# Copying the turned attention probabilities out of PSUM with two engines instead of one, in a two-layer decoder trunk

### Which function is being tuned?

```python
# NSA, one branch (the selected and the window branch are alike at this length)
logits = jnp.einsum('bgrqd,bgkd->bgrqk', q_b, k_b) * scale + bias_w
p = masked_softmax(logits, mask)
o = jnp.einsum('bgrqk,bgkd->bgrqd', p.astype(v_b.dtype), v_b)
...
# FoX
decay = cum_b[..., None] - cum[:, :, None, :]
logits = jnp.einsum('bhqd,bhkd->bhqk', q_b, k).astype(jnp.float32) * scale + decay
p = masked_softmax(logits, mask)
o = jnp.einsum('bhqk,bhkd->bhqd', p.astype(v.dtype), v)
...
return o @ w_out        # 16 heads of 64, then the output projection
```

### Which lines change?

VectorE copies the first head's half (384 columns) of the turned probabilities, ScalarE the second head's, each with a semaphore of its own; TensorE waits for both before it overwrites the banks and before the value products. ScalarE's copy stands first in each iteration, ahead of the heads copy, the exponentials and the weight splits. In NSA, the copy of later compressed probabilities out of the same banks waits for ScalarE's copy.

```diff
+        probT_second = sem("probT_second")
...
                 def heads_hi(k):
                     act.wait_ge(heads_mm, n0 + per * (k + 1))
                     nc.scalar.activation(xhi[:, k, :], ps[:, OB + k % 2, 0:S], ACT.Copy).then_inc(ohi_ready, 1)
+
+                def second_T(n):
+                    act.wait_ge(probT_mm, n + 1)
+                    if n >= 2:
+                        act.wait_ge(heads_mm, n - 1)
+                    nc.scalar.activation(probT[:, n % 2, 1], ps[:, GB + 1, 0:SCORES], ACT.Copy).then_inc(probT_second, 1)
                 for i in range(EARLY_STAGES[kind], N + LAG + 2):
+                    if LAG <= i < N + LAG:
+                        second_T(n0 + i - LAG)
                     if i >= LAG + 2 and (i - LAG - 1) % per == 0:
                         heads_hi((i - LAG - 1) // per - 1)
                     if i < N:
...
                     dve.wait_ge(probT_mm, n + 1)
                     if n >= 2:
                         dve.wait_ge(heads_mm, n - 1)
-                    nc.vector.tensor_copy(probT[:, b], ps[:, GB:GB + 2, 0:SCORES]).then_inc(probT_ready, 1)
+                    nc.vector.tensor_copy(probT[:, b, 0], ps[:, GB, 0:SCORES]).then_inc(probT_ready, 1)
...
                         dve.wait_ge(probcT_mm, g)
-                        dve.wait_ge(probT_mm, g + 5)
+                        dve.wait_ge(probT_second, g + 5)
...
                     if n >= 1:
                         pe.wait_ge(probT_ready, n)
+                        pe.wait_ge(probT_second, n)
...
                 def heads(n):
                     b = n % 2
                     pe.wait_ge(probT_ready, n + 1)
+                    pe.wait_ge(probT_second, n + 1)
```

### What did one profiled run look like?

One profiled execution on the slowest core, in us unless ns is written; L12 is line 12 of the kernel. 1 busy time (PEld: TensorE's weight loads), 2 busy tenths in 40 slices (PEclk: granted clock), 3 DMA queues, 4 the chain that ended last, 5 costly groups with the idle time before them and its releaser, 6 DMA issues.

```text
span 1026.3 us, 14374 instructions
## 1 busy us (share of the span) xinstructions
PE 1011.2 (99%) x5979; PEld 867.0 (84%) x5979; DVE 641.2 (62%) x777; ACT 518.9 (51%) x712; POOL 109.3 (11%) x210
## 2 busy tenths in 40 slices
PE   8999999998999999999999999999999999999997
PEld 7888888897756898888889888888988689888886
DVE  5756555746696765656576655556648776655654
ACT  5544544644465554444565454445546565454442
POOL 0000000312153300000020000001103320000000
PEclk9999999999999999999999999999999999999999
DMA  9757765578203265655556555655675336655551
GB/s 268 250 203 256 237 221 203 164 225 276 94 1 110 97 219 192 202 175 196 194 175 209 202 188 181 204 180 189 206 248 166 120 104 206 204 178 192 204 173 75
DMA packets 138376, 189.58 MB, mean 185 GB/s; under 512 B 7394, under 2 KB 120391, under 8 KB 138312
## 3 DMA queue, kind: packets, MB, share of 16 engines
q1 hardware_dynamic: 133734, 172.83, 50.8%
q0 software_dynamic: 4432, 15.77, 4.5%
q10 hardware_dynamic: 146, 0.07, 0.0%
HBM read 185.99 MB, written 1.09 MB: 182 GB/s over the span
## 4 chain that ended last, share of the span: by engine, by line
PE 91%; DVE 3%; POOL 2%; DMA 1%; ACT 1%; issue 1%; DVEq 0%; POOLq 0%; ACTq 0%
PE ps L1182 88%; PE ps L1572 1%; PE ps L1384 1%; DMA raw<-in_nsa_w_in 1%; POOL ms L417 1%; POOL rstd L419 1%; DVE normed L830 1%; ACT work L546 1%; DVE probT_buf L951 1%; DVE normed L925 1%; POOL ms_half L413 0%; DVE res L814 0%; DMA res<-in_x 0%; DVE work L925 0%; DVE wlo L781 0%
## 5 line engine op out<-in xcount | busy, mean ns | idle before, releaser
L773 DVE TENSOR_TENSOR wlo<-raw,whi 128x2048 fp32r<-128x2048 f32 x145 | 332.7, 2294 | 134.1 <-ACT whi L520 133.9
L1182 PE MATMUL ps<-xhl,whi 128*128 128x512 f32 (+1 forms) x1664 | 389.0, 377 | 0.0
L1182 PEld LDWEIGHTS ps<-xhl,whi 128*128 128x128 f32 x1664 | 288.1, 190 | 50.1 <-issue 2.8
L520 ACT ACTIVATE whi<-raw 128x2048 fp32r<-128x2048 f32 x150 | 286.3, 1909 | 33.1 <-DMA raw<-in_ffn_w_up 9.5
L1182 PEld LDWEIGHTS ps<-xhl,wlo 128*128 128x128 f32 x1536 | 208.1, 191 | 13.9
L1182 PE MATMUL ps<-xhl,wlo 128*128 128x256 f32 x1536 | 213.2, 282 | 0.0
L1182 PE MATMUL ps<-whi,xhl 128*128 128x256 f32 (+1 forms) x640 | 133.6, 318 | 0.0
L1182 PE MATMUL ps<-whi,hhi 128*128 128x512 f32 x320 | 124.9, 390 | 0.0
L1182 PE MATMUL ps<-wlo,hhi 128*128 128x512 f32 x320 | 124.9, 390 | 0.0
L1182 PE MATMUL ps<-whi,hlo 128*128 128x512 f32 x320 | 124.5, 389 | 0.0
L1182 PEld LDWEIGHTS ps<-whi,xhl 128*128 128x128 f32 x640 | 101.5, 191 | 9.6 <-issue 2.6
(11 more groups left out here) (174 smaller groups left out, 770.8 us busy)
## 6 DMA issues: line engine op xcount, KB each, us to landing
raw<-in_ffn_w_down SPq DMA_DIRECT2D x44, 1024.0 KB, 4.8
raw<-in_ffn_w_gate SPq DMA_DIRECT2D x40, 1024.0 KB, 5.2
raw<-in_ffn_w_up SPq DMA_DIRECT2D x40, 1024.0 KB, 5.2
raw<-in_fox_w_in SPq DMA_DIRECT2D x10, 1024.0 KB, 5.4
raw<-in_nsa_w_in SPq DMA_DIRECT2D x8, 1024.0 KB, 5.3
raw<-in_nsa_w_out SPq DMA_DIRECT2D x4, 1024.0 KB, 5.3
raw<-in_fox_w_out SPq DMA_DIRECT2D x4, 1024.0 KB, 4.8
g_post<-in_norm_g POOLq DMA_DIRECT2D x6, 512.0 KB, 4.0
```

Source lines behind the costliest of these rows:

```text
L520: nc.scalar.activation(whi[:, u % RING, :], raw_of(u), ACT.Copy).then_inc(w_hi, 1)
L773: nc.vector.tensor_tensor(wlo[:, u % RING, :], raw_of(u), whi[:, u % RING, :].bitcast(F32), ALU.subtract).then_inc(w_lo, 1)
L1182: return nc.tensor.matmul(out_, l, r, start=start, stop=stop)
```

### What were the times without the change?

| | |
|---|---|
| time, median of 3 (range) | 1026.38 us (1026.32 to 1027.04) |
| the profiled execution: its time, its span | 1028.11 us, 1026.3 us |
| busy in the span: PE, PEld, DVE, ACT, POOL | 99%, 84%, 62%, 51%, 11% |
| granted TensorE clock | 0.997 |
| chain that ended last, by engine | PE 91%, DVE 3%, POOL 2% |
| copy of the turned probabilities (L951, VectorE, 128x768) | 24 of them, median 952 ns |
| ScalarE copies out of PSUM: 128x256 (L645, heads), 128x512 (L568) | mean 368 ns and 596 ns |
| 296 to 310 us (NSA attention), busy | PE 13.18, DVE 13.16, ACT 8.85, POOL 7.94 of 14.00 us |
| 797 to 821 us (FoX attention), busy | PE 23.35, DVE 18.59, ACT 15.27, POOL 9.72 of 24.00 us |

### Did it help?

New time over old: 1.0015, so close to no change.

The changed kernel took 1028.31 us (median of 22 runs) against 1026.57 us (22 runs): ratio 1.0015, 95% interval 1.0008 to 1.0021. It is slower by 1.5 us by this ratio, 1.7 us by the two medians: clear of noise, and small, with the upper end of the interval just above 0.2%. The profiled span went from 1026.3 to 1027.5 us, both at a granted TensorE clock of 0.997.

A forecast was written before the change was run, and what follows sets the result against it. The prediction took TensorE to set the pace where the change acts. Stalls of 3.6 us less relief of 1.9 gave +1.7 us, so 1028.0 us, range 1026.2 to 1030.2, with chance 0.52 of staying within 0.2%.

The forecast's parts named there:

- the whole relief of 2.2 us: Faster case: slack absorbs the stalls at iteration N in both layers, the 2.2 us are kept; 1024.3 us, chance 0.08 faster.
- TensorE sets the pace, and the copy mostly ends in time: Steady stages: TensorE works back to back; VectorE's 0.95 us copy mostly ends before TensorE asks for it.
- Relief of 1.9 us of the 2.2 that TensorE waits for the copy: TensorE's five waits for VectorE's copy, 1.6 us in four and 0.6 in one: halving it returns 1.9 us.
- Stalls of 1.5 and 2.1 us: Iteration N: ScalarE's weight split waits behind its new copy, delaying TensorE's next transposes 1.5 us in NSA, 2.1 in FoX.
- The stalls carry to the end: After iteration N, TensorE is busy without gaps to the layer's end, so both stalls, +3.6 us, should reach the end.
- The rival, that ScalarE's extra half microsecond would hold up the exponentials in every stage: Every stage: exponentials delayed, no relief, the two stalls stand alone; about 1030 us, strongest way to clearly slower (slower: chance 0.40).

### Why was the prediction right, and where its terms were off?

The forecast was 1028.0 us, a little slower and most likely within 0.2%; it came to 1028.31, ratio 1.0015. That it fell within 0.3 us is in part luck: the stalls were put 0.4 us too high and the relief 0.2 us too high, and the two misses go against each other. (Added to 1026.38 us, the forecast's net of +1.7 us gives 1028.1, and the whole relief of 2.2 us gives 1024.2 and not 1024.3.)

**The main cause.** The kernel became slower because ScalarE's new copy stands in program order ahead of a weight split at iteration N (the first one without scores), so that the split now waits for that iteration's transposes. TensorE waits, three links later, for what that split holds up: the low part of the same weight block on VectorE, then VectorE's half of the next copy. TensorE's gap between the transposes there grew from 4.99 to 6.31 us in the sparse layer and from 4.45 to 6.31 us in the FoX layer, 3.18 us in all. With the split put first in that iteration, ahead of the copy, and everything else of the change kept, both gaps went back (4.99 and 4.44 us) and the kernel took 1024.72 us, 0.9980 of before (0.9971 to 0.9989). With the copy left whole on VectorE and only the split made to wait for the transposes, the kernel took 1029.47 us, 1.0022 of before (1.0013 to 1.0031), and the gaps grew to 6.10 and 6.11 us, 2.77 us in all. So the order alone makes a loss of nearly this size, and the shared copy without the late split makes a gain.

**"TensorE sets the pace, and the copy mostly ends in time": right.** Four steady stages of the sparse layer take 11.01 us before and after, with TensorE busy for all of it, though VectorE's work in them fell from 10.07 to 8.59 us.

**"Relief of 1.9 us of the 2.2 that TensorE waits for the copy": 1.72 us, right in sum and wrong in place.** The waits listed for the copy in the kernel before were about 1.3 us in the sparse layer and 0.9 in FoX. The sparse layer gave 1.55 us, more than its waits, and FoX only 0.17. By the gaps between TensorE's transposes, about 1.16 us of the 1.55 came off at or right behind the three listed waits and 0.38 at two places where no wait for the copy is listed; one of these is a wait of 0.20 us put down to "issue", the other gap (291.08 to 293.68 before) fell from 2.60 to 2.47 us. So the listed waits didn't hold all that the copy cost TensorE, and the bound of 2.2 us taken from them holds for the sum only. In FoX the forecast overlooked that ScalarE's half of the second stage's copy queues behind the exponentials of the iteration before. After the change:

```profile
795.82 0.85 PE L1582 MATMUL ps<-cst,work 128*128 128x128 f32 x6
...
797.77 0.55 DVE L960 COPY probT_buf<-ps 128x384 f32<-128x384 f32 x1
...
797.99 0.49 ACT L636 ACTIVATE normed<-normed,nmax 128x256 f32<-128x256 f32 x1
...
798.48 0.47 ACT L652 ACTIVATE probT_buf<-ps 128x384 f32<-128x384 f32 x1
...
799.09 0.85 PE L1582 MATMUL ps<-cst,normed 128*128 128x128 f32 x6 [0.77 <-ACT probT_buf L652]
```

The transposes that it copies had started at 795.82 and run 0.85 us. VectorE's half began at 797.77, ScalarE's not before 798.48, and TensorE waited 0.77 us for ScalarE where it had waited 0.65 for VectorE. This gap grew from 3.15 to 3.27 us, while the one before it shrank from 2.02 to 1.72.

**"Stalls of 1.5 and 2.1 us" (the growth of these two gaps of TensorE): 1.32 and 1.86.** The mechanism is the one foretold, and the term was sized 0.4 us too large over both layers. The forecast added whole durations. In the trace of the sparse layer neighbours on one engine overlap: ScalarE's copy, heads copy and split start 0.39 and 0.26 us apart, though the first two last 0.49 and 0.38, and VectorE's copy starts 0.08 us before the low part ahead of it ends. The low part took 2.29 us here, not the 2.40 that was read before. Against this stand small delays that the forecast left out, above all the 0.10 us from the end of VectorE's copy to the transposes.

**"The stalls carry to the end": right.** From the transposes after the stall to the norm's transposes behind the output projection, the sparse layer takes 343.96 - 324.01 = 19.95 us before and 343.51 - 323.56 = 19.95 after; the FoX layer takes 832.94 - 813.54 = 19.40 us before and 834.17 - 814.77 = 19.40 after. These are the norm's transposes, before and after:

```profile
343.96 1.14 PE L1384 MATMUL ps<-cst,normed 128*128 128x128 f32 x8
...
832.94 1.14 PE L1384 MATMUL ps<-cst,normed 128*128 128x128 f32 x8
```

```profile
343.51 1.14 PE L1393 MATMUL ps<-cst,normed 128*128 128x128 f32 x8
...
834.17 1.15 PE L1393 MATMUL ps<-cst,normed 128*128 128x128 f32 x8
```

The stretch from the stall in the sparse layer to the first transposes of FoX is the same too, to 0.01 us (470.55 and 470.54). Nothing behind the stalls takes them up.

**The rival, that ScalarE's extra half microsecond would hold up the exponentials in every stage: it does not.** The steady stages of the sparse layer show it (11.01 us both times), and so does the run with the shared copy in FoX alone, which took 1029.21 us, 1.0018 of before (1.0009 to 1.0026): one full FoX stall, 6.31 us against 4.45, for a third of the stages.

The Trainium skill, "PSUM — Partial Sum Buffer", section "Engine vs sequencer instructions", calls the queues of ScalarE and VectorE strict FIFO. The trace agrees: the split of 1.92 us needed nothing of the copy ahead of it, and still started 0.65 us after that copy did, though ScalarE had idled 2.10 us before the copy; with the split first it started 1.36 us ahead of the transposes (314.21 against 315.57). The Trainium skill, "PSUM — Partial Sum Buffer", section "Specifications (TRN2)", says that ScalarE and VectorE can read PSUM in parallel as long as they don't meet in a bank. The trace agrees: with both starting at 324.44 us, in two banks, the copies took 0.49 and 0.56 us, and apart, at 318.10 and 322.91, 0.49 and 0.55.

```profile
324.44 0.49 ACT L652 ACTIVATE probT_buf<-ps 128x384 f32<-128x384 f32 x1 [3.77 <-PE ps L1582]
324.44 0.56 DVE L960 COPY probT_buf<-ps 128x384 f32<-128x384 f32 x1 [0.65 <-PE ps L1582]
```

### What carries over to other kernels?

Work handed to an idler engine is placed in an in-order queue, so ask first what stands behind it there and who waits for that: a 0.49 us copy on an engine that was half idle (ScalarE, busy for 51% of the span before) cost 3.2 us in two places, since a weight split behind it fed a chain back to TensorE. A wait for a result that comes later in the loop belongs behind whatever in the queue doesn't need it; here moving the split ahead of the copy turned 1.0015 into 0.9980. And the gain of relieving an engine goes by the waits for it, not by its busy time: 24 copies shortened by 0.40 us each are 9.6 us of VectorE's time and returned 1.7, of waits listed at 2.2.

### What was not expected of the chip and its profile?

Two engines copying from two PSUM banks at once don't slow each other to be seen (above). For 128x384 float32 out of PSUM ScalarE took 487 ns on average and VectorE 552 ns, so the halves are not equal shares; and two halves cost more engine time than the 952 ns of the whole, 1039 ns. Of TensorE's four waits for the two semaphores, the two longest were put down to "issue" (2.9 us), with no engine named, and the other two to an engine (ScalarE 0.8 us, VectorE 0.2 us); with one semaphore, in the run with the copy undivided and the split late, the waits at the same places were named.
